# Query tiles 2 to 5 indexed and searched one tile further ahead; squares and copies exchanged in the key loop

## The edit

Tiles 2 to 5 (`EARLY_TO = 5`) are projected for the index, scored and searched while the tile two before them is attended, not one before. The products of tile 2 with the index keys are put at steps 1 and 2 of tile 0, after a projection and a transpose in the opening. The relu scores of tiles 2 to 5 go round six rooms, not four. VectorE's loop is written apart for them: `select(i + 1)` comes behind the 11 passes for tile i+2 and ahead of its mask. From tile 6 on the order is as before: tile 6 is searched during tile 5. x of the even tiles 2 and 4 is held in a second buffer, the gates in four.

In the key loop, the copy of the transposed x (`copy_hT`) goes from ScalarE to VectorE, and the squares of the keys from VectorE to ScalarE, which reads them from PSUM. GpSimd makes the tables for the compression in step 12 of the key loop and not ahead of it.

```diff
+EARLY_TO = 5
...
-OPENING += [("cmpo", 1, 0, 0)] + [("qT", 0, w, LAST) for w in range(2)] + [p for p in FRONT[0][1] if p[0] == "z"]
+OPENING += front_pieces(2)[0] + [("cmpo", 1, 0, 0)] + [("qT", 0, w, LAST) for w in range(2)] + [p for p in FRONT[0][1] if p[0] == "z"] + [("qiT", 2, 0, LAST)]
...
-    if nxt_:
-        for ch_ in range(nchunks(i_ + 1)):
+    for j_ in ((1, 2) if i_ == 0 else (i_ + 2,) if i_ + 2 <= EARLY_TO else () if i_ + 1 <= EARLY_TO or not nxt_ else (i_ + 1,)):
+        for ch_ in range(nchunks(j_)):
...
             if i_ == 0:
-                at_ = 0
-            RELUS.setdefault(at_, []).extend((i_ + 1, ch_, pair) for pair in range(2))
+                at_ = 0 if j_ == 1 else 1 + ch_
+            RELUS.setdefault(at_, []).extend((j_, ch_, pair) for pair in range(2))
...
+            if j <= EARLY_TO:
+                return RR[m % 6] if m % 6 < 2 else RR_high[m % 6 - 2]
+            return RR[m % 4]
...                                                 # ScalarE, key loop
-                if t + 1 < NT:
-                    copy_hT(t + 1)
                 read_keys(t)
+                square_keys(t)
...
+            def square_keys(t):
+                k = t % 2
+                if t >= 2:
+                    e.wait_ge(v_kr, t - 1)
+                act(ktmp_a[k][:, 0:6, :], PB[0 if k == 0 else 3][:, 0:384].rearrange("p (a b) -> p a b", b=64), AF.Square).then_inc(a_ks, 1)
...                                                 # VectorE, key loop
             def key_squares(t):
                 k = t % 2
-                e.wait_ge(a_kbuf, t + 1)
-                if t >= 2:
-                    e.wait_ge(v_kr, t - 1)
-                tt(ktmp_a[k][:, 0:6, :], kbuf[k][:, 0:6, :], kbuf[k][:, 0:6, :], ALU.mult).then_inc(v_ord, done.tick())
-                e.wait_ge(v_ord, done.n)
+                e.wait_ge(a_ks, t + 1)
                 red(kst[k][:, 0:6], ktmp_a[k][:, 0:6, :]).then_inc(v_kss, 1)
+            def copy_hT(t):
+                e.wait_ge(p_xT1, t + 1)
+                if t >= 2:
+                    e.wait_ge(p_mR, t - 1)
+                e.tensor_copy(out=hT_a[t % 2][:], in_=T0[:]).then_inc(v_hT1, 1)
             for t in range(NT):
                 if t >= 3:
                     copy_KT(t - 3)
+                if t + 1 < NT:
+                    copy_hT(t + 1)
                 key_squares(t)
...                                                 # VectorE, the tiles
+            select(0, SC)
+            for i in range(EARLY_TO - 1):
+                j = i + 2
                 if i >= 1:
                     global_factors(i - 1)
+                    local_factors(i)
+                index_scores(j)
+                if i == 0:
+                    local_factors(i)
+                bracket(j)
+                for it in range(NIT):
+                    search_pass(j, it)
+                    if j + 1 <= EARLY_TO and it == 8:
+                        gates(j + 1)
+                if i >= 1:
+                    residual(i - 1)
+                select(i + 1, big)
+                mask_keys(j)
+            for i in range(EARLY_TO - 1, NQ):
+                if i >= EARLY_TO:
+                    residual(i - 2)
+                global_factors(i - 1)
+                if i >= EARLY_TO:
                     select(i, SC)
+                local_factors(i)
+                if i >= EARLY_TO and i + 1 < NQ:
                     index_scores(i + 1)
...
```

More of the change, by code:

```diff
@@ L129 @@
     at_ = d0
-    if nxt_:
-        for ch_ in range(nchunks(i_ + 1)):
+    for j_ in ((1, 2) if i_ == 0 else (i_ + 2,) if i_ + 2 <= EARLY_TO else () if i_ + 1 <= EARLY_TO or not nxt_ else (i_ + 1,)):
+        for ch_ in range(nchunks(j_)):
             at_ = d0 + 1 + ch_ if ch_ < 2 or i_ >= SELECT_LATE_FROM else d0 + 4 + ch_
-            if i_ + 1 >= SUMS_FROM:
+            if j_ >= SUMS_FROM:
                 at_ = d0 - 1 if ch_ == 0 else d0 + 1 + (ch_ - 1) // 2
@@ L142 @@
         put(d0 - 1 if i_ == 0 else d0 + max(0, min(7, n_ - 3)) if i_ < 5 else min(at_ + 1, s0 - 3), "nsT", i_, 0, LAST)
-    at_ = min(max(at_ + 1, d0 + 1), last_) if i_ else 1
+    at_ = min(max(at_ + 1, d0 + 1), last_) if i_ else 2
     end_ = END["win", i_ + 1] - 2 if nxt_ else FIRST["sel", i_] + 8
@@ L149 @@
         a_, b_ = front_pieces(i_ + 2)
+        ahead_ = i_ + 3 <= EARLY_TO
+        if i_ + 2 <= EARLY_TO:
+            a_ = []
+            if ahead_:
+                b_[2 * (LAST + 1):2 * (LAST + 1)] = front_pieces(i_ + 3)[0]
         if i_ >= MIX_APART:
@@ L153 @@
             a_.insert(0, ("mxT", i_ - 1, 0, LAST))
-        second_ += a_ + b_ + [("qiT", i_ + 2, 0, LAST)]
+        second_ += a_ + b_
+        if ahead_:
+            second_.append(("qiT", i_ + 3, 0, LAST))
+        elif i_ + 2 > EARLY_TO:
+            second_.append(("qiT", i_ + 2, 0, LAST))
     elif i_ >= 1:
@@ L328, in build @@
         RSx = sbuf(es, "RSx", [128, 3, NQ])
-        G = [sbuf(es, "G%d" % k, [128, 24]) for k in range(3)]
+        G = [sbuf(es, "G%d" % k, [128, 24]) for k in range(4)]
         wi = [sbuf(es, "wi%d" % k, [128, 4]) for k in range(2)]
@@ L414, in build @@
             RR += [junk8[:, k * 2048:(k + 1) * 2048].bitcast(BF16).rearrange("p (a b) -> p a b", b=512) for k in range(2)]
+            RR_high = [SC[:, 2048 + k * 512:2560 + k * 512].bitcast(BF16).rearrange("p (a b) -> p a b", b=512) for k in range(4)]
             negd = sbuf(es2, "negd", [128, S_LEN], BF16)
@@ L446, in relu_room @@
         def relu_room(j, m):
-            return RR1[m] if j == 1 else RR[m % 4]
+            if j == 1:
+                return RR1[m]
+            if j <= EARLY_TO:
+                return RR[m % 6] if m % 6 < 2 else RR_high[m % 6 - 2]
+            return RR[m % 4]
         def hT_of(j):
+            if j in (2, 4, 6):
+                return xh[:, 0:1024].rearrange("p (a b) -> p a b", b=128)
             return hT_1 if j == 1 else hT_b
@@ L493, in build @@
         g_xs = sem("g_xs")
-        a_hT1 = sem("a_hT1")
+        v_hT1 = sem("v_hT1")
+        a_ks = sem("a_ks")
         a_kbuf = sem("a_kbuf")
@@ L535, in build @@
         g_rs1 = sem("g_rs1")
+        g_gc = sem("g_gc")
         v_qs1 = sem("v_qs1")
@@ L640, in load_cs2 @@
                 if j >= 2:
-                    e.wait_ge(g_qr, normed(j))
+                    e.wait_ge(g_gc, j - 1)
                     e.wait_ge(d_cs2, 16 * (j - 1))
@@ L704, in _ @@
             load_cs2(2)
+            load_x2(3)
             e.wait_ge(p_hid, 4)
@@ L708, in _ @@
             load_residual(0)
+            load_cs2(3)
             for i in range(NQ):
@@ L714, in _ @@
                     load_masks(i + 1)
-                if i + 3 < NQ:
+                if i + 4 <= EARLY_TO + 1:
+                    load_x2(i + 4)
+                elif EARLY_TO + 1 < i + 3 < NQ:
                     load_x2(i + 3)
-                if i + 3 < NQ:
+                if 1 <= i and i + 3 < NQ:
                     load_cs2(i + 3)
@@ L739, in x_transpose @@
                 if t >= 1:
-                    e.wait_ge(a_hT1, t)
+                    e.wait_ge(v_hT1, t)
                 for c in range(8):
@@ L745, in project_first @@
             def project_first():
-                e.wait_ge(a_hT1, 1)
+                e.wait_ge(v_hT1, 1)
                 for c in range(8):
@@ L764, in project @@
                 bA, bC, bR = (0, 1, 2) if k == 0 else (3, 4, 5)
-                e.wait_ge(a_hT1, t + 1)
+                e.wait_ge(v_hT1, t + 1)
                 if t >= 2:
                     e.wait_ge(a_kbuf, t - 1)
+                    e.wait_ge(a_ks, t - 1)
                 for c in range(8):
@@ L822, in hidden @@
                     e.wait_ge(a_kbuf, NT)
+                    e.wait_ge(a_ks, NT)
                     e.wait_ge(a_V, NT)
@@ L1040, in _ @@
                         cast_done(e, NT - 1)
-                        e.wait_ge(a_hT1, NT)
+                        e.wait_ge(v_hT1, NT)
                     if (kind, j, w, part) == ("q", 0, 0, 0):
@@ L1093, in scale_x @@
                 act(xn_a[k][:, 0:n], xt_a[t % 3][:, 0:n], AF.Copy, scale=RS[:, t:t + 1]).then_inc(a_xn1, 1)
-            def copy_hT(t):
-                e.wait_ge(p_xT1, t + 1)
-                if t >= 2:
-                    e.wait_ge(p_mR, t - 1)
-                act(hT_a[t % 2][:], T0[:], AF.Copy).then_inc(a_hT1, 1)
             def read_keys(t):
@@ L1130, in _ @@
             rms(1)
-            copy_hT(0)
             scale_x(1)
@@ L1187, in read_out_job @@
                 if kind == "qi":
-                    if j >= 2:
-                        e.wait_ge(g_qi, j - 1)
+                    if j != 1:
+                        e.wait_ge(g_qi, max(j - 1, 1))
                     if j >= 3:
@@ L1192, in read_out_job @@
                             e.wait_ge(v_R, 2 * (PAIR[j - 2, nchunks(j - 2) - 1, 1] + 1))
[L1193 to L1196, removed]
+                    if j >= 4:
+                        e.wait_ge(v_cB, j - 3)
+                    if j:
```

(82 more changed lines are left out.)

1 line of the change is left out of this document (removed).

## The computation

```python
def dsa_branch(q, k, v, qi, ki, wi):            # group B, k = 256 keys for each query
    logits = jnp.einsum('bthd,bsd->bths', qi_b, ki) * (IDX_DIM ** -0.5)
    score = jnp.einsum('bths,bth->bts', jax.nn.relu(logits), wi_b)   # 4 index heads
    score = jnp.where(key_pos[None, None, :] <= t[None, :, None], score, NEG)
    _, idx = lax.top_k(score, topk)             # then softmax attention over the chosen keys
...
    o_cmp, p_cmp = compressed_branch(qn, kc_cmp, vc_cmp)             # group A
    sel_idx = selection_indices(p_cmp)          # top 16 blocks of 64 keys by p_cmp
    o_sel = selected_branch(qn, ks_r, heads(vs, G), sel_idx)
    o_win = window_branch(qn, kw_r, heads(vw, G))
    o_nsa = g[..., 0:1] * o_cmp + g[..., 1:2] * o_sel + g[..., 2:3] * o_win
...
    mixed = jnp.concatenate([o_nsa * silu(z_n), o_dsa * silu(z_d)], axis=-1)
    return x + jnp.einsum('bsc,cd->bsd', mixed, w_out)
```

## The kernel as it stood

| | before |
|---|---|
| time, median of 3 runs | 1393.16 us (1391.14 to 1394.59) |
| the profiled execution, its own time | 1396.2 us |
| span of its slowest core (core 5) | 1394.7 us |
| spans of all cores | 1384.2 to 1394.7 us |
| TensorE busy | 1169.3 us, 84% |
| VectorE busy | 1016.4 us, 73% |
| ScalarE busy | 1082.4 us, 78% |
| GpSimd busy | 663.1 us, 48% |
| chain that ended last: TensorE, VectorE, ScalarE, issue | 47%, 19%, 17%, 11% |

### Profiler output for the unedited kernel

One profiled execution on the slowest core, in us unless ns is written; L12 is line 12 of the kernel. 1 busy time (PEld: TensorE's weight loads), 2 busy tenths in 40 slices (PEclk: granted clock), 3 DMA queues, 4 the chain that ended last, 5 costly groups with the idle time before them and its releaser, 6 DMA issues.

```text
span 1394.7 us, 35441 instructions; the slowest of 8 cores (1384.2 to 1394.7 us)
## 1 busy us (share of the span) xinstructions
PE 1169.3 (84%) x10856; PEld 605.9 (43%) x10856; DVE 1016.4 (73%) x1700; ACT 1082.4 (78%) x1386; POOL 663.1 (48%) x851
## 2 busy tenths in 40 slices
PE   2888877767777678888898998989989899899896
PEld 1555545433333234343444343444434445445453
DVE  2787884728878787787969696986959869769501
ACT  4787852566767568887888888898988889889786
POOL 1676778158677385483827180725408036020200
PEclk9999997877989899999999999999999999999998
DMA  7786535040110101101010101010000100100000
GB/s 245 162 199 174 172 118 111 23 78 21 51 36 16 51 2 36 52 2 51 9 44 5 48 2 51 2 51 2 19 34 2 34 19 2 34 2 2 32 17 31
DMA packets 32864, 71.24 MB, mean 51 GB/s; under 512 B 6320, under 2 KB 15536, under 8 KB 32560
## 3 DMA queue, kind: packets, MB, share of 16 engines
q1 hardware_dynamic: 30960, 62.69, 14.9%
q0 software_dynamic: 1728, 6.29, 3.0%
HBM read 66.87 MB, written 8.39 MB: 54 GB/s over the span
## 4 chain that ended last, share of the span: by engine, by line
PE 47%; DVE 19%; ACT 17%; issue 11%; POOL 2%; SPq 1%; DMA 1%; DVEq 1%; ACTq 1%; POOLq 0%
PE p_pp L729 26%; PE p_ff L729 12%; PE p_oo L729 8%; DVE s_junk L1494 7%; ACT s_ET L1077 6%; ACT s_RR L1077 2%; DVE s_thr L1301 2%; DVE s_ktmpa L1296 2%; ACT s_junk L1077 1%; DVE s_kbufa L1296 1%; PE p_ff L732 1%; ACT s_xna L1077 1%; DVE s_ksta L1307 1%; DVE s_SC L1304 1%; ACT s_mixT L1077 1%
## 5 line engine op out<-in xcount | busy, mean ns | idle before, releaser
L1077 ACT ACTIVATE s_ET<-p_pp 128x1024 bf16<-128x1024 f32 x644 | 643.7, 1027 | 126.4 <-PE p_pp L729 111.2
L1494 DVE TENSOR_SCALAR_CACHE_REDUCE s_junk<-s_SC,s_thr 128x768 uint8<-128x768 f32 (+13 forms) x154 | 421.4, 2737 | 16.4 <-DVE s_thr L1301 0.2
L729 PEld LDWEIGHTS p_oo<-s_Vaug,s_ET 128*128 128x128 bf16 x4960 | 231.5, 99 | 170.3 <-issue 55.8
L729 PE MATMUL p_oo<-s_Vaug,s_ET 128*128 128x65 bf16 x4960 | 259.8, 196 | 14.7 <-ACT s_OcmpA L1077 9.3
L1763 POOL TENSOR_TENSOR s_OselA<-s_OselA,s_cfB 128x512 f32<-128x512 f32 x15 | 15.8, 1054 | 381.7 <-DVE s_SC L1437 277.3
L729 PE MATMUL p_pp<-s_QMT,s_KT 128*128 128x512 bf16 x544 | 166.2, 387 | 25.4 <-ACT s_ET L1077 15.4
L729 PE MATMUL p_ff<-s_wQb,s_xhb 128*128 128x512 bf16 (+1 forms) x600 | 156.2, 373 | 21.6 <-ACT s_mixT L1077 13.8
L729 PE MATMUL p_pp<-s_i,s_negd 128*128 128x512 bf16 x540 | 167.7, 393 | 0.0
L729 PE MATMUL p_pp<-s_QdT,s_KT 64*128 64x512 bf16 x544 | 108.6, 394 | 17.6 <-DVE s_negd L1301 10.5
L1301 DVE TENSOR_SCALAR s_thr<-s_thr,s_widths 128x1 f32<-128x1 f32 x330 | 80.5, 244 | 36.2 <-DVE s_thr L1301 0.9
L1437 DVE COPY s_SC<-p_ff 128x512 f32<-128x512 f32 (+1 forms) x60 | 39.5, 668 | 78.9 <-PE p_ff L729 78.5
(11 more groups left out here) (226 smaller groups left out, 2047.6 us busy)
## 6 DMA issues: line engine op xcount, KB each, us to landing
s_xta<-x_all SPq DMA_DIRECT2D x32, 512.0 KB, 5.9
s_wst<-wQ SPq DMA_DIRECT2D x32, 291.5 KB, 4.0
s_xr<-x_own SPq DMA_DIRECT2D x16, 512.0 KB, 4.0
s_xt<-xT_own SPq DMA_DIRECT2D x15, 512.0 KB, 4.0
y<-s_xr SPq DMA_DIRECT2D x15, 512.0 KB, 2.7
s_csa<-cs_all SPq DMA_DIRECT2D x32, 64.0 KB, 2.2
s_w1b<-w POOLq DMA_DIRECT2D x4, 512.0 KB, 9.4
s_wKb<-w POOLq DMA_DIRECT2D x4, 512.0 KB, 12.7
```

What stands on the lines that cost most here:

```text
L729: return e.matmul(out, lhsT=lhsT, rhs=rhs, start=start, stop=stop, skip_group_check=True)
L1077: return e.activation(out=out, in_=in_, func=func, **kw)
L1494: e.tensor_scalar(out=junk8[:, 0:n], in0=SC[:, 0:n], scalar1=thr[:, 0:1], scalar2=None, op0=ALU.is_ge, op1=ALU.add, accum_out=thr[:, 1:2]) ...
```

## Measured

Change in run time: +0.63%.

| | before | after |
|---|---|---|
| time, median | 1393.48 us (1391.14 to 1394.59) | 1402.32 us (1399.37 to 1403.94) |
| ratio to before, 95% interval | 1 | 1.0063 [1.0042, 1.0085] |
| the profiled execution, its own time | 1396.2 us | 1399.37 us |
| span of its slowest core | 1394.7 us | 1397.8 us |
| spans of all cores | 1384.2 to 1394.7 us | 1392.7 to 1397.8 us |

The kernel is 0.63% slower, about 8.8 us, where 1376 us was forecast. From here on the traces are read on core 0, unless core 5 is named. One profiled execution, that of the kernel with cast and index query first, had cores 0 to 3 at a lower clock than the others, so it is read on core 5.

A forecast was written before the change was run, and what follows sets the result against it. VectorE's chain of select, index scores, search and mask was taken to bound 300 to 550 us. Early start 30 less 16 given back is 14, clock 3, key loop 0: 1393 - 14 - 3 = 1376 us, range 1360 to 1391.

The forecast's parts named there:

- VectorE's chain bounds 300 to 550 us, not TensorE: Between 300 and 550 us VectorE's select, index scores, search and mask set the pace, busy about 41 of 50 us.
- The chain starts some 30 us earlier: In the opening, VectorE scores tile 2 at about 285 us, not after 315.7: some 30 us gained.
- Part is given back: In tile 4, the "sel" steps wait for the search of tile 5, since select stands behind it: about 16 us lost.
- A better granted clock, 3 us: A TensorE that idles less may be granted a better clock: some 3 us gained.
- The key loop: 0 us: VectorE swaps a 0.83 us squaring for a copy of about 0.73 us; VectorE sets the pace, so 0 us counted.
- The strongest way to slower: Copy adds 0.4 us to each of 32 key tiles (13 us), late select outweighs early start: about 1405 us; slower 0.11.

The follow-up runs named there:

- the exchange in the key loop alone: Kernel before with only copy of transposed x on VectorE, key squares on ScalarE, compression tables in step 12: 1379.8 us, ratio 0.9904.

## Afterwards

### Why the prediction was wrong

The forecast was 1376 us, 17 us faster. Measured was 1402.3 us, ratio 1.0063 [1.0042, 1.0085], 8.8 us slower. The main cause: the change puts the index projection of tile 2 into the opening, where TensorE, in order, waits 15.4 us for a cast that GpSimd has queued behind work waiting for the search of tile 1. With the cast alone moved ahead of that work the kernel takes 1393.5 us, and TensorE waits 10.7 us at the next thing that GpSimd makes there, the rotated index query. With both moved ahead, and nothing else changed, it takes 1384.1 us, ratio 0.9929 [0.9912, 0.9946]: these two places in GpSimd's order cost 1.0063 - 0.9929 = 1.3%, some 18.6 us. The parts then add up, in ratios to the kernel before times 1393 us: the exchange in the key loop alone -13.4 us (0.9904), the two places on GpSimd +18.6 us, all the rest of the look-ahead +3.5 us. The last is only what lies between two of the runs (0.9904 and 0.9929), and its interval comes down to about zero. The look-ahead without the exchange took 1415.1 us, and 0.9904 x 1.0160 = 1.0062 agrees with the 1.0063 of both.

Point by point:

- **VectorE's chain bounds 300 to 550 us, not TensorE.** This is the step that failed. It was read from VectorE's 41 busy us of 50 (34 in the first of its two stretches) and TensorE's 36 to 37. Cutting the search of tiles 2 to 5 in the old kernel from 11 passes to 6 takes 45 us of work from VectorE ahead of these masks, and the kernel became 14.4 us faster (0.9897 [0.9868, 0.9926]), not 45. TensorE had waited for the masks for 10.5 us in three waits, and that row is where most of the gain could have been read: of the 14.8 us by which tiles 0 to 4 got shorter, 10.0 were idle time of TensorE, and 4.8 were the same 1396 matmuls done faster, at a granted clock of 0.90 and not 0.87. The remaining idle time of TensorE there is many short waits, 19.9 us for ScalarE's Exp and 13.7 us for its Silu of z, and those stay when the masks come early. The Trainium skill says, under "Perfetto Trace Analysis", section "Identifying the Most-Contended Engine", that the engine with the highest occupancy is the most contended and is to be optimized first, TensorE being judged by other measures than its matmul time; in this stretch that would be VectorE, and the run with six passes bears this out only in part: a third of the time taken from it came back.
- **The chain starts some 30 us earlier.** VectorE began to score tile 2 at 284.2 us against an estimate of 285, and the mask of tile 5 came 24 us earlier on core 0. That the estimate was met is luck: the key loop ended 12.8 us earlier, and the opening, from the mask of tile 1 to the first result of tile 0, took 33.0 us and not 10.3; neither was foreseen. With cast and index query of tile 2 moved ahead, and the later index queries ahead of the norm on GpSimd, the scores began at 267.6 us. And the early start brought no time: the attention of tiles 0 to 4 ("cmp" of tile 0 to "cmp" of tile 5) took 240.1 us before, 241.9 after, and 241.1 in the kernel just named. The waits for the masks were gone there too, but TensorE was not busy for 59.3 us of that stretch, against 61.3 before: it now waited 9.6 us for the mixed outputs that GpSimd makes, and for others. Of these, 4.3 us come where GpSimd had the factors for tile 2 at 418.0 us and began at 428.5, since its loop waits for the index scores of tile 5 first. What brings the rest was not isolated.
- **Part is given back because "sel" of tile 4 waits for the search of tile 5, about 16 us.** This wait did not come. `QM` of tile 4 was written at 485.4 us, and TensorE came to its transposes at 491.8, out of the "dsa" steps of tile 4, without waiting; in tiles 0 to 4 it waited for `QM` 2.3 us in all. The lead was lost elsewhere: after the mask of tile 5 VectorE had no work from 494.7 to 521.9 us, 27.2 us idle, because tile 6 is not scored ahead, and the mask of tile 6 came 7.7 us later than before. What the late select costs by itself was not isolated: with select alone moved to the middle of the search the kernel was slower still, 1411.2 us, because TensorE then waited 14.0 us in two waits (1.6 us in the changed kernel) for a PSUM bank that the residual, still behind the search, had to free, the longer time, 9.8 us, with the transposes of the next tile's queries.
- **A better granted clock, 3 us.** Not seen in the changed kernel: TensorE did not idle less over tiles 0 to 4 (66.3 us not busy, 61.3 before), and the granted clock over them was 0.87 in both. Where it did idle less, with six passes in the old kernel, the clock was 0.90.
- **The key loop: 0 us.** Wrong by 13.4 us (0.9904 [0.9887, 0.9920] with the exchange alone). The copy was sized well, 679 ns against 0.73 us, and the square on ScalarE took 498 ns. Two things were missed. On core 0, 28 key tiles took 150.6 us before and 143.2 with the exchange alone (51.3 to 201.9 us, 45.0 to 188.3). The copy is no shorter than the square that it replaces on this core (0.68 and 0.64 us); VectorE's busy time fell by 2.6 us, its idle time by 4.7, from 19.2 to 14.4 us, as the sum no longer waits for VectorE's own square and the copy waits for nothing. And GpSimd's tables, which were left out of the forecast, had stood ahead of its first scaling of x; the last section shows that. How the 13.4 us divide between the two was read from traces, about 7 and 6 us, and not run apart.
- **The strongest way to slower** was the copy between TensorE's transpose and its projection (13 us) and a late select, together some 1405 us. That is near the 1402.3 us measured, but by luck: the copy cost nothing, and the late select is not what the loss rests on. The opening, where the change adds two operations to TensorE's queue, was not looked at for what they wait for.

Also the waits for the rotated index queries in tiles 0 to 2, 19.7 us in the changed kernel, are no cause of their own: with the cast and index query of tile 2 moved ahead and these waits removed too the kernel took 1383.2 us against 1384.1, and the time went into other waits.

### What to carry to other kernels

To judge what earlier work can gain, read the waits that end with it on the engine that sets the end (here 10.5 us) before the busy shares, and if in doubt shorten the work and measure (here 14.4 us). When an operation moves forward in an in-order queue, ask for each of its operands where the maker has it in its own queue and what that queue is waiting for: one cast and one rotation behind a blocked instruction cost 18.6 us, more than the 14.4 us that 45 us less search gave. And small work put ahead of a loop on an idle engine is not free when it waits for a late transfer: here some 6 us, by the traces.

### What the runs showed of the hardware

The compression tables stood first on GpSimd and waited 27.6 us for small constants, with the first scaling of x behind them. Timelines of GpSimd and of TensorE, kernel before, core 5:

```profile
29.60 0.40 POOL L1704 CAST s_w2b<-s_w2f 128x256 bf16<-128x256 f32 x1 [27.57 <-DMA s_gkc<-gk]
...
31.29 1.20 POOL L1725 TENSOR_SCALAR s_xna<-s_xta,s_RS 128x512 bf16<-128x512 f32 x1
```

```profile
32.74 1.01 PE L732 MATMUL p_ff<-s_i,s_xna 128*128 128x128 bf16 x8 [7.93 <-POOL s_xna L1725]
```

With the exchange alone, the same two, core 5:

```profile
26.86 0.69 POOL L1734 TENSOR_SCALAR s_xna<-s_xta,s_RS 128x512 bf16<-128x512 f32 x1 [24.83 <-DVE s_RS L1312]
```

```profile
28.30 1.01 PE L733 MATMUL p_ff<-s_i,s_xna 128*128 128x128 bf16 x8 [3.46 <-ACT s_xna L1080]
```

The scaling starts 4.4 us earlier and TensorE waits 3.5 us and not 7.9. The tables were not moved apart from the exchange, so no run gives their price alone.

VectorE copies 1024 bf16 columns from PSUM in 679 ns, about the 690 ns that it takes for 512 f32 columns. The Trainium skill, "VectorE: DVE Perf Modes", section "What auto-detection actually checks", says that the engine takes its double-rate mode 2×_1P if every tensor is 16-bit with unit step; the trace agrees.

VectorE's multiply of two f32 tensors in SBUF (the squares, 384 columns) took 0.56 us at its shortest and 1.08 us at its longest in the same kernel. The Trainium skill, "SBUF — State Buffer", section "Who interferes with whom", says that a VectorE instruction with two SBUF inputs contends with a GpSimd instruction that reads SBUF. This spread is in keeping with that, but no run here took GpSimd's work away to show it.
